# Expert weights in smaller pieces, a fourth down-projection buffer, another load order, and filler products on TensorE in a two-layer hybrid encoder

## The edit

The gate-up weights of a pair are loaded in two halves, the first four blocks of 128 rows and the last four; in DRAM each half is two runs of 8 KB per partition, where the whole was one run of 32 KB. Each half has its own semaphore, PE waits for each ahead of its 16 products and reports each half as done. There are four down buffers (the third in units 91 to 98, the fourth in units 8 to 15); `slot_w` and `slot_v` move to units 74 and 75. Ahead of the fourth store SP now issues down 2 in place of gate-up 1; gate-up 1 follows the store, its second half only when the first gather has landed; down 3 comes next. Down weights are loaded up to two pairs ahead. The reading of `flag` moves from behind pair 14 to the head of the expert layer on PE, ACT, DVE and POOL. PE multiplies constants into a bank that nobody reads (`keep_busy`) in three places: 8 products of 512 columns after L847, 3 and 6 at the head of `moe`, and 7 ahead of the transposes of layer 1. Some semaphores are shared.

```diff
-        gu = [units(a, 16).rearrange("p (h k n) -> p h k n", h=2, k=KT) for a in (18, 42)]
-        dn = [units(a, 8).rearrange("p (h f n) -> p h f n", h=2, f=FE // P) for a in (34, 58, 8)]
+        gu_half = [[units(a + 8 * j, 8).rearrange("p (h x) -> p h x", h=2) for j in range(2)] for a in (18, 42)]
+        gu = [units(a, 16).rearrange("p (j h k n) -> p j h k n", j=2, h=2, k=KT // 2) for a in (18, 42)]
+        dn = [units(a, 8).rearrange("p (h f n) -> p h f n", h=2, f=FE // P) for a in (34, 58, 91, 8)]
...
-        slot_w = units(91).rearrange("p (t h c) -> p t h c", t=NT, h=2)
-        slot_v = units(92).rearrange("p (t h c) -> p t h c", t=NT, h=2)
+        slot_w = units(74).rearrange("p (t h c) -> p t h c", t=NT, h=2)
+        slot_v = units(75).rearrange("p (t h c) -> p t h c", t=NT, h=2)
...
+            def gate_up_load(L, e, j):
+                src = w_gu[L, e, :, :].rearrange("p (h j x) -> p j h x", h=2, j=2)
+                sp.dma_start(gu_half[e % 2][j], src[:, j, :, :]).then_inc(w_gs[e % 2][j], 16)
+
             def moe_loads(L):
                 B = NPAIR * L
                 for t in range(NT):
                     if t == NT - 1:
                         sp.wait_ge(p_o, 16 * L + 8)
-                        sp.dma_start(gu[1], w_gu[L, 1, :, :]).then_inc(w_gs[1], 16)
+                        sp.dma_start(dn[2], w_dn[L, 2, :, :]).then_inc(w_ds[2], 16)
                     sp.wait_ge(s_h, NT * (2 * L + 1) + t + 1)
                     sp.dma_start(h_dram[L][t * P:(t + 1) * P, :], HTOK[1][:, t, :]).then_inc(r_hd, 16)
-
+                gate_up_load(L, 1, 0)
+                sp.wait_ge(e_xg[0], 16 * (4 * L + 1))
+                gate_up_load(L, 1, 1)
                 sp.wait_ge(r_lg, 4 * (L + 1))
-                sp.dma_start(dn[2], w_dn[L, 2, :, :]).then_inc(w_ds[2], 16)
+                sp.dma_start(dn[3], w_dn[L, 3, :, :]).then_inc(w_ds[3], 16)
                 sp.dma_start(GAIN[2 * L + 2], gains[2 * L + 2, :, :]).then_inc(ld_gain, 16)
                 for e in range(2, NPAIR):
-                    sp.wait_ge(e_GU, B + e - 1)
-                    sp.dma_start(gu[e % 2], w_gu[L, e, :, :]).then_inc(w_gs[e % 2], 16)
-                    if e > 2:
-                        sp.dma_start(dn[e % 3], w_dn[L, e, :, :]).then_inc(w_ds[e % 3], 16)
+                    for j in range(2):
+                        sp.wait_ge(e_GU, 2 * (B + e - 2) + j + 1)
+                        gate_up_load(L, e, j)
+                    d = e + 2 if e < 8 else e
+                    if d not in (8, 9) or e < 8:
+                        sp.wait_ge(e_D, B + d - 3)
+                        sp.dma_start(dn[d % 4], w_dn[L, d, :, :]).then_inc(w_ds[d % 4], 16)
...
+            def keep_busy(bank, n):
+                for _ in range(n):
+                    mm(bank[:, :], ident, pc[:, 0:U], start=True, stop=True)
...
                 mm(pb[h][:, :], ones, osq[:, h, :], start=True, stop=True).then_inc(n_ss, 1)
+            keep_busy(pb[4], 8)
...
-            def gate_up_products(out, xT, w):
-                for k in range(KT):
+            def gate_up_products(out, xT, w, j):
+                for n in range(KT // 2):
+                    k = j * (KT // 2) + n
...
                 pe.wait_ge(r_fl, L + 1)
+                more = nc.tensor.value_load(flag[0:1, 0:1], min_val=0, max_val=TOK)
...
-                    pe.wait_ge(w_gs[e % 2], 16 * (8 * L + e // 2 + 1))
...
-                    gate_up_products(pb[2 + e % 2], xgT[e % 2], gu[e % 2]).then_inc(e_GU, 1)
+                    for j in range(2):
+                        pe.wait_ge(w_gs[e % 2][j], 16 * (8 * L + e // 2 + 1))
+                        gate_up_products(pb[2 + e % 2], xgT[e % 2], gu[e % 2], j).then_inc(e_GU, 1)
...
+                keep_busy(pb[3], 3)
                 pe.wait_ge(r_sel, 6 * L + 5)
                 for t in range(NT):
                     i = tr(pb[7][:, t * P:(t + 1) * P], slot_w[:, t, :, :], ident)
                 i.then_inc(r_tt, 1)
+                keep_busy(pb[3], 6)
                 transposes(0)
...
                 o = ov[L]
-                more = nc.tensor.value_load(flag[0:1, 0:1], min_val=0, max_val=TOK)
                 with pe.If(more > CAP):
...
+            pe.wait_ge(s_x, X_DONE[1] + 3)
+            keep_busy(pb[0], 7)
             transpose_h(2)
```

More of the change, by code:

```diff
@@ L318, in trunk_program @@
         pb = [ctx.enter_context(nc.psum_tensor(f"bank{i}", [P, U], f32)) for i in range(8)]
[L321 to L322 removed]
+        ld_c, ld_p, ld_w4 = (sem(n) for n in ("constants_loaded", "params_loaded", "w4_then_wab_then_dist_loaded"))
         ld_gain = sem("gain_loaded")
@@ L363, in trunk_program @@
         r_hd = sem("h_stored")
-        w_gs, w_ds = sems("gate_up_loaded", 2), sems("down_loaded", 3)
+        w_gs = [sems(f"gate_up_loaded{s}_half", 2) for s in range(2)]
+        w_ds = sems("down_loaded", 4)
         e_xg = sems("expert_gathered", 4)
@@ L442, in moe_loads @@
                         with sp.Fori(lo, NPAIR) as e:
-                            g_src = w_gu[L, bass.ds(e, 1), :, :].rearrange("o p n -> (o p) n")
+                            g_src = w_gu[L, bass.ds(e, 1), :, :].rearrange("o p (h j x) -> (o p) j h x", h=2, j=2)
                             d_src = w_dn[L, bass.ds(e, 1), :, :].rearrange("o p n -> (o p) n")
                             sp.wait_ge(o["pe"], e * 4 + 4 * (r - 1) * NPAIR)
-                            sp.dma_start(gu[0], g_src).then_inc(o["w"], 16)
+                            for j in range(2):
+                                sp.dma_start(gu_half[0][j], g_src[:, j, :, :]).then_inc(o["w"], 16)
                             sp.dma_start(dn[2], d_src).then_inc(o["w"], 16)
@@ L460, in moe_loads @@
                         if s == 1:
-                            sp.wait_ge(e_GU, NPAIR)
+                            sp.wait_ge(e_GU, 2 * NPAIR)
                         sp.dma_start(aw[s], w_qkv[s, :, :, :]).then_inc(ld_wc[s], 16)
             def first_loads(L):
-                sp.dma_start(gu[0], w_gu[L, 0, :, :]).then_inc(w_gs[0], 16)
+                for j in range(2):
+                    gate_up_load(L, 0, j)
                 for s in range(2):
@@ L928, in _ @@
             out_proj(0, lambda k: OA[:, k, :] if k < 4 else OB[:, k - 4, :])
-            def gate_up_products(out, xT, w):
-                for k in range(KT):
+            def gate_up_products(out, xT, w, j):
+                for n in range(KT // 2):
+                    k = j * (KT // 2) + n
                     for h in range(2):
                         cols = slice(CAP * h, CAP * h + CAP)
-                        i = mm(out[cols, :], xT[:, k, cols], w[:, h, k, :], start=(k == 0), stop=(k == KT - 1))
+                        i = mm(out[cols, :], xT[:, k, cols], w[:, j, h, n, :], start=(k == 0), stop=(k == KT - 1))
                 return i
@@ L1037, in moe @@
                             pe.wait_ge(o["dve"], e * 3 + (3 * R + 1))
-                            pe.wait_ge(o["w"], e * 32 + 32 * (R + 1))
-                            i = gate_up_products(pb[2], xgT[0], gu[0])
+                            pe.wait_ge(o["w"], e * 48 + 48 * (R + 1))
+                            for j in range(2):
+                                i = gate_up_products(pb[2], xgT[0], gu[0], j)
                             i.then_inc(o["pe"], 1)
@@ L1316, in moe @@
                 act.wait_ge(r_fl, L + 1)
+                more = nc.scalar.value_load(flag[0:1, 0:1], min_val=0, max_val=TOK)
                 def xT_copy(e):
@@ L1351, in moe @@
                 o = ov[L]
-                more = nc.scalar.value_load(flag[0:1, 0:1], min_val=0, max_val=TOK)
                 with act.If(more > CAP):
@@ L1808, in moe @@
                 v.memset(yt[1], 0.0).then_inc(r_sel, 1)
+                dve.wait_ge(r_fl, L + 1)
+                more = nc.vector.value_load(flag[0:1, 0:1], min_val=0, max_val=TOK)
                 def xT_copy(e):
@@ L1839, in moe @@
                 o = ov[L]
-                more = nc.vector.value_load(flag[0:1, 0:1], min_val=0, max_val=TOK)
                 with dve.If(more > CAP):
@@ L2112, in moe @@
                                       None, bounds_check=last_row, oob_is_err=False).then_inc(e_sc[1], 16)
+                more = g_.value_load(flag[0:1, 0:1], min_val=0, max_val=TOK)
                 for e in range(NPAIR - 1):
@@ L2119, in moe @@
                 o = ov[L]
-                more = g_.value_load(flag[0:1, 0:1], min_val=0, max_val=TOK)
                 with pool.If(more > CAP):
```

27 lines of the change are left out of this document (12 added, 15 removed).

## The computation

```python
def hier_moe(h, w_group, w_expert, w_gate, w_up, w_down):
    ...
    g_logit = (t @ w_group).astype(f32)
    _, g_sel = lax.top_k(g_logit, 1)
    ...
    top_v, top_i = lax.top_k(e_sel, TOP_K_INNER)
    ...
    for g in range(N_GROUPS):
        hg = jax.nn.silu(jnp.einsum('td,edf->tef', t, w_gate[g])) * jnp.einsum('td,edf->tef', t, w_up[g])
        out = out + jnp.einsum('tef,efd->td', hg * comb[:, g, :, None], w_down[g])
    return out.reshape(B, L, Dm)
```

## Where the time went without the edit

| what | value |
|---|---|
| median of three runs | 1323.79 us |
| the profiled execution, own time | 1326.56 us |
| its span, first to last instruction | 1324.8 us |
| PE busy | 1143.3 us (86%) |
| DVE / ACT / POOL busy | 388.0 / 277.8 / 224.3 us |
| moved by DMA | 272.68 MB |
| mean granted TensorE clock | 0.941 of 2.4 GHz |

### Its profile

How to read it: one execution, slowest core, us unless ns; L and a number is a source line. 1 busy time by engine, 2 the same in 40 slices (tenths; PEclk the granted TensorE clock), 3 DMA queues, 4 the chain that set the end, 5 groups by cost and what they waited for, 6 DMA issues and landing times.

```text
span 1324.8 us, 14633 instructions
## 1 busy us (share of the span) xinstructions
PE 1143.3 (86%) x5994; PEld 567.4 (43%) x5994; DVE 388.0 (29%) x878; ACT 277.8 (21%) x620; POOL 224.3 (17%) x250
## 2 busy tenths in 40 slices
PE   5999999999799699598888876999999598888874
PEld 3444444467689445233222223455445333222221
DVE  2511321344465424311111115005823411111116
ACT  3111333412432201111111103005701111111111
POOL 1000000146660000111111002004600211111002
PEclk9999999999899899699989988999999699989888
DMA  9210200000001351699999976007200689999974
GB/s 371 86 64 16 97 17 0 0 0 1 2 2 66 124 231 74 246 409 431 425 429 427 430 310 256 0 0 293 110 17 32 261 360 431 426 431 426 427 326 180
DMA packets 26685, 272.68 MB, mean 206 GB/s; under 512 B 7072, under 2 KB 7600, under 8 KB 16688
## 3 DMA queue, kind: packets, MB, share of 16 engines
q1 hardware_dynamic: 17392, 254.82, 46.2%
q0 software_dynamic: 9216, 16.80, 3.4%
HBM read 265.29 MB, written 23.07 MB: 218 GB/s over the span
## 4 chain that ended last, share of the span: by engine, by line
PE 66%; DMA 24%; DVE 5%; ACT 2%; issue 2%; POOL 1%; SPq 0%; POOLq 0%; DVEq 0%; ACTq 0%
DMA arena<-w_gu_dram 22%; PE bank L622 15%; PE bank L934 12%; PE bank L908 9%; PE bank L1065 5%; PE bank L718 3%; PE bank L942 2%; PE bank L670 2%; PE bank L681 2%; PE bank L1086 1%; PE bank L1095 1%; PE bank L540 1%; PE bank L1108 1%; DVE arena L1830 1%; DMA arena<-h_dram,arena 1%
## 5 line engine op out<-in xcount | busy, mean ns | idle before, releaser
L934 PE MATMUL bank<-arena 128*64 128x512 f32 x1024 | 256.7, 660 | 59.5 <-DMA arena<-w_gu_dram 50.4
L622 PE MATMUL bank<-arena 128*128 128x512 f32 x448 | 195.8, 594 | 0.7 <-ACT arena L1151 0.7
L934 PEld LDWEIGHTS bank<-arena 128*64 128x64 f32 x1024 | 79.6, 151 | 234.3 <-issue 165.6
L942 PE MATMUL bank<-arena 128*64 128x512 f32 x512 | 116.9, 599 | 19.2 <-ACT arena L1330 19.2
L622 PEld LDWEIGHTS bank<-arena 128*128 128x128 f32 x448 | 84.4, 190 | 107.3 <-issue 105.5
L908 PE MATMUL bank<-arena 128*128 128x512 f32 x256 | 115.2, 603 | 0.0
L1816 DVE TENSOR_TENSOR arena<-arena,bank 128x256 f32<-128x256 f32 x32 | 13.5, 421 | 306.0 <-ACT arena L1326 306.0
L2104 POOL DMA_INDIRECT yk_dram<-arena x30 | 30.1, 1003 | 402.8 <-DVE arena L1822 402.8
L1326 ACT ACTIVATE arena<-bank 128x256 f32<-128x256 f32 x32 | 12.3, 384 | 293.2 <-PE bank L934 293.2
L908 PEld LDWEIGHTS bank<-arena 128*128 128x128 f32 x256 | 48.0, 193 | 54.5 <-issue 54.4
L1065 PE MATMUL bank<-arena 128*128 128x512 f32 x160 | 68.9, 593 | 0.9 <-ACT arena L1151 0.9
(11 more groups left out here) (262 smaller groups left out, 1334.0 us busy)
## 6 DMA issues: line engine op xcount, KB each, us to landing
arena<-w_gu_dram SPq DMA_DIRECT2D x32, 4096.0 KB, 23.8
arena<-w_dn_dram SPq DMA_DIRECT2D x32, 2048.0 KB, 29.0
arena<-w_in_dram SPq DMA_DIRECT2D x7, 2048.0 KB, 8.2
arena<-w_out_dram SPq DMA_DIRECT2D x2, 4096.0 KB, 12.1
arena<-yk_dram SPq DMA_DIRECT2D x16, 512.0 KB, 7.0
arena<-w_qkv_dram SPq DMA_DIRECT2D x3, 2048.0 KB, 19.1
h_dram<-arena SPq DMA_DIRECT2D x8, 512.0 KB, 2.6
arena<-mconst_dram SPq DMA_DIRECT2D x1, 2816.0 KB, 18.4
```

Source lines behind the costliest of these rows:

```text
L622: i = mm(pb[m % 4][:, :], wchunk[c % 3][:, k, (m % 4) * P:(m % 4 + 1) * P], HT[:, k, :], start=(k == 0), stop=(k == KT - 1))
L934: i = mm(out[cols, :], xT[:, k, cols], w[:, h, k, :], start=(k == 0), stop=(k == KT - 1))
L942: i = mm(pb[5 + c][cols, :], aT[:, f, cols], w[:, h, f, c * U:(c + 1) * U], start=(f == 0), stop=(f == 1))
```

## On the chip

The kernel now needs 1.6% less time.

The changed kernel took 1303.17 us (median of 4 runs, 1301.56 to 1304.88) against 1323.13 for the kernel before (1322.15 to 1329.55): a ratio of 0.9844, 95% interval 0.9815 to 0.9874. It is faster by 20 us where 29 were forecast. The time lies inside the range, and 8 us above the predicted 1295. The profiled execution has a span of 1303.1 us against 1324.8, 21.7 less; its mean granted clock is 0.965 in place of 0.941.

What follows compares the result with a forecast made beforehand. Transfers were taken to bound the expert layers: per layer 11 (head) - 4 (pieces) + 6.5 (tail) = 13.5 us, twice 27, plus 2 for constant products, 29 us off 1323.79: 1295 us, range 1281 to 1311.

Steps and rivals of the forecast that it cites:

- the slower rival: Middle of expert layers: PE, stopped twice per pair, is granted 1.2 GHz throughout; 1435 us, chance 0.04.
- the head is not won back: Expert layer's head: constants and reading `flag` hold pair 0 where it is; 5.5 us gained, not 11; 1306 us, chance 0.14.
- the forecast's 548: Expert layer's head: PE starts pair 0's gate-up near 548 us in the trace, after `flag`, constants and its table; 550.95 before.
- Head less pieces: Expert layer: 11 us gained by filling the queue at its head, less 4 us for 8 KB pieces.
- The pause that stayed: Expert layer's head: queue idle between gate-up 1's first half and the first gather, 2 us left of 12.8.
- The pieces: Gate-up loads: 8 KB pieces run slower than 32 KB ones, at 12 ns a piece, costing 4 us per layer.
- The tail: Expert layer's end, last gate-up landing to first addition after `combine`: 8.5 us gained, less 2 for YK, so 6.5 per layer.
- 3.17 us that I ascribe to reading `flag`: Before the last pair: PE's unnamed wait is reading `flag` behind pair 14; 3.17 us go when reading moves.
- only 16 products, 3.4 us at 2.4 GHz, follow T: Last pair: with halves, 3.4 us of gate-up products follow the last landing, in place of 8.68 us.
- The read-back of YK: Expert layer's end: pair 14's scatter and YK's reading hold DVE up 0 to 4 us; 2 taken.
- the 10.8 after T of the sum: Expert layer's end: first addition after `combine` comes 10.8 us after the last gate-up landing, without YK's hold-up; 19.3 before.
- The fillers: Constant products after L847 and ahead of layer 1's transposes keep PE's clock up: 1 us each, 2 in all.

Runs made afterwards that it cites:

- flag_late: The changed kernel with `flag` read behind pair 14 again on PE, ACT, DVE and POOL: 1301.53 us, 0.9837 of the kernel before.
- no_block_pe: The changed kernel without PE's part of the block for further rounds and its branch: 1302.62 us, 0.9846 of the kernel before.
- the two with the early scatter: The changed kernel with pair 14's scatter sent early with other rows, with PE's block (1301.92 us) and without it (1301.64 us).
- whole_gate_up: The changed kernel with gate-up weights loaded whole in 32 KB pieces; order, constants and early `flag` kept: 1307.62 us, 0.9882 of the kernel before.
- order_only: The kernel before with only the new load order and fourth down buffer; whole gate-up loads, late `flag`, no constants: 1312.4 us, ratio 0.9892.

## Review

### Why the prediction was right, and where it was short

**The bound, the order and the sign: right.** Transfers bound the expert layers. Filling the queue at their head made the last gate-up load land sooner, and PE's clock in the middle did not fall (0.98 to 1.00), so the slower rival fell. The first gather landed 4.1 us after its issue where 4.5 stood, but it went out 12.6 us after the first issue, not 10.4 to 11.4. Of the rival "the head is not won back" the mechanism came true and the price only in part, and the measured time lies nearer to that rival's 1306 than to 1295: counted from the layer's first issue, pair 0 began after 25.3 us as before (25.4), where the forecast's 548 meant 22.4. The constants held it, not `flag`. Gate-up 2's first half went out after 29.0 us, where the forecast meant 25.9 and it was 34.4 before; that it stands at 551.29 beside a forecast of 551 is luck, since this layer begins 3.3 us earlier in the trace. Still the queue was full until then (426 GB/s from 548 to 552), since down 3 and the rest of gate-up 1 stood in it. So most of the gain came all the same.

**Head less pieces: 7 us a layer predicted, 4.0 and 4.3 found** (the last half lands after 250.9 and 249.7 us, before after 254.9 and 254.0). The step that failed is the end of the stream. Up to there the sum nearly holds: added up from stretches of 2 us, the first 20 MB after the first issue are moved 9.6 and 8.4 us sooner than before (11 predicted), the first 90 MB 6.9 and 5.8 (7 predicted). But the prediction let T, the landing of the last piece, move with the stream; a loss at the stream's end stood at nothing in the sum, and it is 2.9 and 1.5 us.

The emptier queue of the last 8 us makes 1.3 and 0.4 of that (249 and 303 GB/s after 320 and 325). Another 1.0 and 0.7 are an estimate: from the first issue to T the queue has moved 405 GB/s in 250.94 us and 407 in 249.71, before 397 in 254.93 and 399 in 254.00, so 0.3 to 0.4 MB more. The scatter of pair 14 now goes out ahead of T (766.97) and not behind it (781.27 after 780.5). What empties the queue more no run here shows. In the four other traces with the same loads (flag_late, no_block_pe and the two with the early scatter) the last half lands after 249.1 to 250.2 and 248.1 to 249.9 us, so a microsecond or two of this is chance.

The pause that stayed is 2.8 us, not 2, and the gaps beside it 2.0. The pieces cost 0.22 us in each of 15 pairs, 3.3 us, where I took 4. The Trainium skill ("DMA: Bandwidth & Descriptors", "Why small descriptors are slow (HBM only)") gives a fixed overhead of about 3 cycles a packet beside a cycle for 32 bytes, by which I had estimated 1.5 us a layer. The trace does not agree: 3.3 us are twice that, and the measurement decides.

**The tail: 6.5 us a layer predicted, 5.9 and 4.3 found** (19.3 to 13.4 and 18.6 to 14.3 us from T to the first addition). The size is near, the parts are not as I had them.
- "3.17 us that I ascribe to reading `flag`": the reading is 0.4 to 1.2 us. The branch is the rest; with the reading gone, 2.70 and 2.83 us stay, and they go when PE's block is taken out. The rows of before could not part the two, and the text had named the branch as what it would be if the time stayed.
- "only 16 products, 3.4 us at 2.4 GHz, follow T": in the first layer that came true in spite of the branch. PE came to the last pair at 768.16, after the first half had landed (766.6), and at a low clock (0.57 from 768 to 772), but it reached the last half before it landed: the weights are waited for until 773.28, and `combine` starts at 783.23, 10.0 us after the landing, as without the block. In the second layer `combine` starts 11.8 us after it; there PE was late, by 1.8 us.
- The read-back of YK: foreseen as "late next" with a hold-up of 2 us. It was the last wait in both layers; the first addition came 2.6 and 3.5 us later than the 10.8 after T of the sum. That it hides what PE loses to the branch I had missed.

On the branch the Trainium skill has two sentences. "Advanced Engine Details and Errata" ("Control Flow Timing") puts a compare-and-branch at some 108 ns; by that the 2.70 us could not be one. "Runtime: NRT & Kernel Launch" ("Instruction fetch mechanics") says that a taken branch out of the fetched pages makes the engine wait for a fetch. The trace agrees with the second in this much: the time goes with the block. That it is a fetch no run here shows.

**The fillers: 2 us predicted, 0 found in the medians.** The one after L863 gave 1.45 us as forecast (1), the one ahead of the transposes nothing (1 predicted). I also took a constant for one product of 0.43 us, but 33 constants leave 66 records: each is two. The 8 after L863 thus run for 7.03 us, not 3.5, until 1.5 us ahead of the work that waits, so that their price came out nearly right with a wrong length; and the clock stays at 1.00 in the stretch from 454 to 456:

```profile
454.00:456.00 2.00, 2.00 (x6) 0.65 (x4) 1.93 (x4) 0.00 (x0) 0.00 (x0) 1.00 0.00 0
```

The 9 at the head take 10.1 us, not 5.2 to 7.7, and they, not the gather, set when pair 0 starts.

**The sum.** Predicted 2 x (7 + 6.5) + 2 = 29; found in the traces 9.9 + 8.6 + 1.45 = 20, and 1.8 us outside the change. Of the 9 us that are missing, 4.4 lie at the stream's end, 2.8 in the tail behind T, 1.3 in the head less pieces and 0.5 in the fillers, by the change's one trace.

### What to carry to other kernels

A stream of loads that bounds a stage is helped by anything that lets the next load go out earlier. Ask of each edit whether it moves the last load or shortens what stands behind it: here the order did the first and the halves the second. Take the landing of the last load from the kernel's own trace, and don't reckon it from the middle: here the stream's last pieces gained less than its middle. When two waits end a stage within a few us of each other, price both, and ask what a branch costs apart from the flag it tests. Split a load where its consumer can start on a part, but lay it out so that each part is one long run: at 9 to 10 ns a piece the two runs of 8 KB took some 4 of the 25 us that the change gives with one run of 16 KB, though the two intervals overlap.

### What the runs showed of the hardware that was not expected

- **Indirect transfers land sooner beside 2 MB loads.** All 30 scatters, min, median and max from issue to landing, in the changed kernel and in whole_gate_up:

```profile
DMA to landing us min/median/max: 8.1/10.3/11.0
```

```profile
DMA to landing us min/median/max: 5.5/20.1/31.4
```

  With pieces of 16, 8 and 4 KB in 2 MB loads the medians are 10.4, 10.3 and 9.9 us; with 32 KB in 4 MB loads 20.7 before, 20.1, and 15.9 in order_only. They don't follow the piece below 16 KB. Whether the size of a load or its longest piece sets it was not tried.
- **SP's issues grow long when many pieces are outstanding.** Issuing a load of down weights took 434 ns in the median (483 at most) before, 466 ns (2275) with 8 KB pieces ahead of it, 7398 ns (11792) with 4 KB. What the longer issues cost by themselves was not tried.
